# Contiguous parts of x and halves of weight units, and the place of one group of products in TensorE's order

## The diff under test

The host lays x out so that each of its four parts is one contiguous block of 512 KB, and the first unit and the last three so that each half is one contiguous block; before, each row of 4 KB of a part of x was 16 KB from the next, and each row of a half 8 KB from the next. The bytes, their destinations, their semaphores and the order of the transfers are the same. In TensorE's order slab 4 of `gate_c` and the second level's products now come ahead of `mix`.

```diff
--- before.py
+++ after.py
@@ -303,12 +303,16 @@
         @block.sync
         def _(sp):
 
+            def half_unit(u, e):
+
+                return wall[u][e * 64:e * 64 + 64, :].rearrange("q (r d) -> (q r) d", r=2)
+
             for n, (first, after) in enumerate(X_PARTS):
-                sp.dma_start(xin[:, first:after, :], x_t[:, first:after, :]).then_inc(slice_in[n], 16)
+                sp.dma_start(xin[:, first:after, :], x_t[n].rearrange("p (k t) -> p k t", t=T)).then_inc(slice_in[n], 16)
                 if n == 0:
-                    sp.dma_start(ring[:, 0, 0:D], wall[0][:, 0:D]).then_inc(part_in, 16)
+                    sp.dma_start(ring[:, 0, 0:D], half_unit(0, 0)).then_inc(part_in, 16)
                 elif n == 3:
-                    sp.dma_start(ring[:, 0, D:2 * D], wall[0][:, D:2 * D]).then_inc(raw_in[0], 16)
+                    sp.dma_start(ring[:, 0, D:2 * D], half_unit(0, 1)).then_inc(raw_in[0], 16)
 
             lent_free = [None, None, None, (unit_done, end("kv")), (s["v_t"], HEADS), (s["lv_t"], 2 * HEADS),
                          (s["lv_p"], 2 * HEADS), (s["s_mm"], 2 * (NC - 1)),
@@ -324,8 +328,8 @@
                 if u < NU - LATE:
                     sp.dma_start(places[place], wall[u]).then_inc(raw_in[place], 16)
                 else:
-                    sp.dma_start(places[place][:, 0:D], wall[u][:, 0:D]).then_inc(slice_in[u - (NU - LATE)], 16)
-                    sp.dma_start(places[place][:, D:2 * D], wall[u][:, D:2 * D]).then_inc(raw_in[place], 16)
+                    sp.dma_start(places[place][:, 0:D], half_unit(u, 0)).then_inc(slice_in[u - (NU - LATE)], 16)
+                    sp.dma_start(places[place][:, D:2 * D], half_unit(u, 1)).then_inc(raw_in[place], 16)
                 if u == 1:
                     sp.dma_start(const[:, :], const_d).then_inc(s["const_in"], 16)
             sp.wait_ge(s["y_out"], 1)
@@ -682,10 +686,9 @@
             level_corrections(0, 32)
             pool_weights()
             quarters_back()
-            gate_c([3])
+            gate_c([3, 4])
+            level_products(1, 64)
             mix()
-            level_products(1, 64)
-            gate_c([4])
             q_features()
             gate_c([5])
             level_corrections(1, 64)
@@ -1681,7 +1684,11 @@
     ]
     parts += [rows_of(w1[:, n * D:(n + 1) * D]) for n in range(FFN // D)]
     parts.append(rows_of(w2))
-    return np.concatenate(parts, 0).reshape(NU, 2, P, D).transpose(0, 2, 1, 3).reshape(NU, P, 2 * D)
+    units = np.concatenate(parts, 0).reshape(NU, 2, P, D)
+    wall = units.transpose(0, 2, 1, 3).reshape(NU, P, 2 * D).copy()
+    for u in [0] + list(range(NU - LATE, NU)):
+        wall[u] = units[u].reshape(P, 2 * D)
+    return wall
 
 
 def _cols(a):
@@ -1741,7 +1748,7 @@
         bias = np.concatenate([gm_bs[:, at:at + OWN].T, np.zeros((P - OWN, 4), f32)], 0)
         window = padded[core * OWN:core * OWN + T]
         own = {
-            "x_t": window.T.reshape(KT, P, T).transpose(1, 0, 2),
+            "x_t": window.T.reshape(KT // 2, 2, P, T).transpose(0, 2, 1, 3).reshape(KT // 2, P, 2 * T),
             "x_own": halves(window[T - OWN:]),
             "ws_d": ws.reshape(P, 4 * OWN),
             "const_d": _constants(core),
```

## The program it belongs to

```python
def hybrid_mixer(h, w_in, ...):
    z = h @ w_in
    ...
    o = gated_delta_rule(heads(q), heads(k), heads(v), g, beta)      # needs a triangular solve per chunk
    ...
    u, vg = jnp.split(jax.nn.gelu(gm_in, approximate=False), 2, axis=-1)
    vg = layernorm(vg, gm_ln_g, gm_ln_b)
    vc = vg.reshape(B, S // GM_CHUNK, GM_CHUNK, GM_GROUPS, GM_W // GM_GROUPS)
    ws = gm_ws * jnp.tril(jnp.ones((GM_CHUNK, GM_CHUNK), gm_ws.dtype))
    mixed = jnp.einsum('gts,bnsgc->bntgc', ws, vc) + gm_bs.T[:, :, None]
    c = u * mixed.reshape(B, S, GM_W)
    ...
    merged = jnp.sum(gates * proj, axis=2)
    return merged @ w_out

def reference(x, mem, ...):
    x = x + hybrid_mixer(rmsnorm(x, norm_mix[l]), ...)
    x = x + memory_cross_attention(rmsnorm(x, norm_xa[l]), mem, ...)
    x = x + squared_relu_mlp(rmsnorm(x, norm_mlp[l]), mlp_w1[l], mlp_w2[l])
    return rmsnorm(x, norm_f)
```

## Baseline

| | before |
|---|---|
| time, median of 3 runs | 328.18 us (327.8 to 328.63) |
| time of the profiled execution | 328.12 us |
| its span, slowest core | 326.3 us (cores 323.5 to 326.3) |
| TensorE busy | 303.5 us (93%) |
| VectorE busy | 144.7 us (44%) |
| ScalarE busy | 114.9 us (35%) |
| GpSimd busy | 48.2 us (15%) |
| DMA moved | 103.66 MB, mean 318 GB/s, 16010 packets |
| chain of waits by engine | PE 71%, DMA 20%, DVE 5% |

### Profiler output for the unedited kernel

How to read it: one execution, slowest core, us unless ns; L and a number is a source line. 1 busy time by engine, 2 the same in 40 slices (tenths; PEclk the granted TensorE clock), 3 DMA queues, 4 the chain that set the end, 5 groups by cost and what they waited for, 6 DMA issues and landing times.

```text
span 326.3 us, 4675 instructions; the slowest of 8 cores (323.5 to 326.3 us)
## 1 busy us (share of the span) xinstructions
PE 303.5 (93%) x1883; PEld 159.3 (49%) x1883; DVE 144.7 (44%) x346; ACT 114.9 (35%) x244; POOL 48.2 (15%) x71
## 2 busy tenths in 40 slices
PE   8999999999999998999999999999999999975673
PEld 3588888855435566555463423384733333221110
DVE  0847988996998836766562310132201101100001
ACT  1683438058987263053016532142302122000001
POOL 0000000000130389898500000000000000000000
PEclk9799999999999999999999999999999999999999
DMA  7999999999999999999999999999999999999971
GB/s 183 262 318 343 337 325 333 336 375 264 306 359 316 334 318 334 343 338 336 336 346 332 338 327 331 338 331 334 334 335 338 341 334 339 335 336 341 309 240 41
DMA packets 16010, 103.66 MB, mean 318 GB/s; under 512 B 1906, under 2 KB 2418, under 8 KB 4340
## 3 DMA queue, kind: packets, MB, share of 16 engines
q1 hardware_dynamic: 14976, 101.36, 93.2%
q10 hardware_dynamic: 1012, 2.00, 2.4%
HBM read 103.09 MB, written 0.26 MB: 317 GB/s over the span
## 4 chain that ended last, share of the span: by engine, by line
PE 71%; DMA 20%; DVE 5%; ACT 1%; issue 1%; SPq 1%; ACTq 0%; DVEq 0%
PE ps L370 25%; DMA ring<-wall 18%; PE ps L406 5%; PE ps L403 5%; PE ps L411 5%; PE ps L493 4%; PE ps L363 4%; DMA cols<-cols_d 2%; PE ps L501 2%; PE ps L538 2%; PE ps L848 2%; PE ps L870 2%; PE ps L822 2%; PE ps L855 2%; PE ps L723 1%; PE ps L530 1%
## 5 line engine op out<-in xcount | busy, mean ns | idle before, releaser
L370 PE MATMUL ps<-ring,h_last 128*64 128x512 f32 x128 | 31.6, 602 | 0.0
L370 PE MATMUL ps<-ring,lhs 128*64 128x512 f32 x120 | 27.4, 596 | 0.4 <-DVE lhs L1601 0.4
L403 PE MATMUL ps<-x_hi,w_hi 128*128 128x512 f32 x64 | 27.0, 421 | 0.3 <-ACT x_hi L964 0.3
L370 PE MATMUL ps<-ring,buf 128*64 128x512 f32 x88 | 20.8, 601 | 6.8 <-DMA ring<-wall 6.8
L406 PE MATMUL ps<-x_lo,w_hi 128*128 128x512 f32 x64 | 25.7, 401 | 0.3 <-DVE x_lo L1243 0.3
L956 POOL TENSOR_TENSOR a_conv<-tap_tmp,a_conv 128x256 f32<-128x256 f32 x30 | 23.1, 770 | 2.4
L954 POOL TENSOR_TENSOR tap_tmp<-a_feat,cols 128x256 f32<-128x256 f32 x31 | 20.6, 666 | 17.0 <-DVEq L1398 14.7
L1652 DVE TENSOR_TENSOR lhs<-ps,rows 128x512 f32<-128x512 f32 x1 | 0.7, 691 | 43.0 <-ACT rstd L1215 43.0
L1286 DVE SCALAR_TENSOR_TENSOR buf<-buf,cols 128x509 f32<-128x509 f32 (+2 forms) x24 | 18.0, 750 | 0.9
L411 PE MATMUL ps<-x_hi,w_lo 128*128 128x512 f32 x64 | 16.1, 394 | 0.0
L370 PEld LDWEIGHTS ps<-ring,buf 128*64 128x64 f32 x88 | 5.8, 136 | 20.9 <-issue 11.6
(11 more groups left out here) (311 smaller groups left out, 512.3 us busy)
## 6 DMA issues: line engine op xcount, KB each, us to landing
ring<-wall SPq DMA_DIRECT2D x62, 1024.0 KB, 22.5
buf<-wall SPq DMA_DIRECT2D x20, 1024.0 KB, 28.2
late_ring<-wall SPq DMA_DIRECT2D x6, 1024.0 KB, 27.9
ring<-wall SPq DMA_DIRECT2D x6, 512.0 KB, 25.9
buf<-x_t SPq DMA_DIRECT2D x4, 512.0 KB, 9.9
mem_buf<-wall SPq DMA_DIRECT2D x2, 1024.0 KB, 12.8
mem_buf<-mem_d ACTq DMA_DIRECT2D x1, 1024.0 KB, 11.6
buf<-wall SPq DMA_DIRECT2D x2, 512.0 KB, 27.9
```

What stands on the lines that cost most here:

```text
L370: ins = t.matmul(ps[e * 64:e * 64 + 64, bank, :], left, w[:, e * HALF:(e + 1) * HALF], start=first, stop=last)
L403: t.matmul(ps[:, n % HEADS, :], w, x_hi[:, k, :], start=k == 0, stop=False)
```

## Expected

The prediction took the DMA stream of weights to bound the kernel. With the order at 0, contiguous parts at 0.9 us and little from the end's halves, 328.2 - 0.9 = 327.3 us, range 325.5 to 328.7 us.

## Measured

The kernel now needs 0.69% less time.

| | before | after |
|---|---|---|
| time, median of 10 runs each | 328.34 us (326.91 to 330.13) | 326.12 us (325.19 to 327.58) |
| ratio after/before | | 0.9931, 95% interval 0.9908 to 0.9955 |
| span of the profiled execution, slowest core | 326.3 us | 323.6 us |
| TensorE busy | 303.5 us | 303.9 us |
| DMA moved | 103.66 MB in 16010 packets | the same |

The kernel became 2.2 us (0.69%) faster. The predicted way and range held, but the forecast gain was 0.9 us, and a change within 0.3% had been given the larger chance (0.50 against 0.40 for a gain over 0.3%). In the first comparison of the experiments many runs had cores of one die at a lower clock and are left out, so its intervals are wide.

A forecast was written before the change was run, and what follows sets the result against it.

The forecast's parts named there:

- The stream bounds the kernel, and the engines never lack work: Whole kernel: about 103 MB of weights set the time, with loads issued long before they land; busy share 1.00.
- The wait of 1.5 us, and with it the order, is worth 0: Mixed products: removing TensorE's 1.5 us wait for normalised tokens brings 0, as the last units land no sooner.
- The 11.9 us of TensorE's waits at the end: From 287 us on: TensorE waits 6.8 us for units in the ring and 5.1 us in lent places.
- A byte costs the DMA engines less when x is contiguous, worth 0.9 us: Start, 5 to 15 us: contiguous parts bring 0.9 us if the stride costs a third of 2.9 us.
- the 2.9 us: Start, 5 to 15 us: 1.0 MB less moved than at 341 GB/s, or 2.9 us.
- The rest of the slow start: Start: the remainder belongs to 4 KB packets, small transfers beside them and eight cores starting together, none of which changes.
- Little from the halves at the end: End: little expected, as halves moved 300 GB/s at share 0.81, no less per busy engine than whole units.

The follow-up runs named there:

- the first comparison of the experiments: First of the comparisons beside the kernel before, which took 330.9 us there; the contiguous layout alone measured 0.9983 in it.
- a second pair: Order of the products alone against the whole change, second comparison: 4 KB packets at the start took 233 and 210 ns.

## Afterwards

### Why the prediction was right in its way and short in its size

The main cause of the gain, where comparisons of times could tell, is the order of the products, the part that I had priced at zero. With it alone, no byte moved otherwise, the kernel took 0.9941 of the time before (0.9904 to 0.9979), and on another chip 0.9969 (0.9931 to 1.0008). The whole change measured 0.9931 and, on the chip of the 0.9941, 0.9915; the contiguous layout alone 0.9983 and 0.9994, neither clear of 1. The order (slab 4 of the gate and the second level's products ahead of the mixed ones) let TensorE pass the stretch around them, from the transposes ahead of slab 3 to the first new values, in 11.7 us instead of 14.9 us (means of 32 and 40 cores). So the range held in part by luck: the term that I had put at 0 brought 1.7 us by itself in the comparison that came out clear (331.1 to 329.4 us), against the 0.9 us of my whole sum.

**"The stream bounds the kernel, and the engines never lack work": this step failed.** I had read busy shares of 1.00 over long windows of one core as a stream that is always fed. It is fed only while TensorE frees places, and at about 127 us SyncE's next unit waits for the second level's products, 4.3 us before and 2.5 us after in the slowest core. With seven needless products put at the mixed products (6.3 us) SyncE waited 8.9 us or more for the second level's, the DMA engines went idle for 4.8 us between 130 and 150 us and the kernel took 1.0101 of the time (1.0033 to 1.0169). Even the five cores whose clock did not fall moved only 12.2 MB between 130 and 170 us, against 13.6 MB; in three others it fell ahead of the added products, and they were the slowest. With the same products put at 266 us, on another chip, it took 0.9988 (0.9956 to 1.002).

**"The wait of 1.5 us, and with it the order, is worth 0": this step failed, though not by the wait itself.** Where the clock stayed up, the cores with the wait moved 13.55 MB between 130 and 170 us and the cores of the new order 13.60 MB, a difference of 0.1 us. What I had no term for is the clock. With the old order the stretch took 13.2 us at the full clock, and 16.3 to 18.4 us in 16 of 40 cores, where the granted clock of a window of 8 us fell to between 0.50 and 0.69; these cores moved 12.73 MB, which is 2.4 us of the stream less. With the new order no core of 32 took over 13.1 us. The 11.9 us of TensorE's waits at the end are no slack for this, since bytes that are not moved at 130 us make the last units themselves later. In a core of the layout alone the products of the second level took 3.67 us at a granted clock of 0.50, against 2.07 us at 1.00. The page "TensorE: Matmul & The Clock Gate" of the Trainium skill, in "HAM oscillation — how this bites in real kernels", tells of a like chain, a wait for a transfer, longer than the waits here, after which the next products run at the lower clock; the trace agrees as to the lower clock. But in that core the clock was low ahead of a wait of only 0.29 us, so the wait is not the only trigger. Ahead of it stand products of 32 and 64 columns, which both orders have, and with the new order too the clock fell there in 5 of 32 cores, though only for about 3 us. The two moves of the new order, the gate's slab and the second level's products ahead of the mixed ones, were never made one at a time, so which of them keeps the clock up stays open.

**"A byte costs the DMA engines less when x is contiguous, worth 0.9 us": the mechanism was right, the size about right, by a guess.** That the stride costs a third of the 2.9 us was assumed (and a third is 1.0 us, not 0.9). The 768 packets of 4 KB at the start took 240 ns from rows 16 and 8 KB apart and 223 ns from contiguous ones, which is 48 x 17 ns = 0.8 us per engine; in a second pair it was 1.1 us. The rest of the slow start stays in part: 5 to 10 us still moved only 274 GB/s. The page "DMA: Bandwidth & Descriptors" of the Trainium skill lists, in "Latency and other measured facts", row pitches that are large powers of two (from 512 KB up) as slow to read, and advises to pad the pitch or to lay tiles out contiguously. The pitches here are far smaller and so is the cost, but its sign agrees.

**"Little from the halves at the end": mis-sized.** The packets of the last three units took 196 ns before and 187 ns after, about 0.5 us per engine; they stayed at 198 ns on average where only the order or only the start was changed. I had divided 300 GB/s by a share of 0.81 in one 3 us window in which most queues were already running out, and that says little of a packet's cost.

**Why the layout's 1.3 to 1.6 us did not show by itself stays open.** One reading is that a faster stream has fewer transfers on their way when TensorE comes late: on one chip the DMA engines stood idle for 1.5 us between 130 and 170 us with the layout alone, and 0.1 us with the order changed too, and there the layout took the median from 329.36 to 327.99 us. But with the layout alone on the other chip they were idle for 0.4 us only, and the times (0.9941 x 0.9994 = 0.9935 against 0.9915, interval 0.9876 to 0.9954) do not show that the parts help each other.

What stays open is how the 2.2 us of the first measurement divide. In its pair of profiles only one core of the kernel before had lost its clock, the DMA engines were idle for 0.5 us at most between 130 and 170 us in any core, and by 70 us, ahead of any effect of the order, 22.3 MB were in against 21.8 MB (medians of the cores), which is 1.5 us at 340 GB/s. In that pair the layout, or chance in the rate of the memory, had the larger share. The order came out clear only on a chip where TensorE's clock had stretches at 0.81 in every kernel and its waits for units behind 200 us were short, 1.5 to 5.1 us with the layout alone against 6.9 to 11.9 us in the kernel before of the result. That TensorE's lateness weighs more there is likely and was not tested.

### What to carry to other kernels

A DMA share near 1.00 over a long window does not mean that TensorE has slack. Look at which product the queue's next issue waits for, and put that product early: TensorE's lateness ahead of such a point can cost the stream even with 12 us of waits for data behind it. Compare the bytes moved and the length of packets as well as the busy share. Look at the granted clock of every core and not of the slowest alone. Test slack by a dummy delay of several microseconds at two places, on one chip if it can be had.

### What the runs showed of the hardware that was not expected

- The granted clock fell to between 0.50 and 0.69 (windows of 8 us) around a wait of 0.3 to 1.9 us, in 16 of 40 cores at the same place of the same order and in each of its five traces, from one core to five.
- In those 16 cores the 8 KB packets of the weights took 397 ns each between 130 and 170 us, against 383 ns in the other 24, and from 100 to 130 us no longer than theirs (396 and 397 ns); the DMA engines were idle for only 1.2 us of these 40 us.
- The same 4 KB rows into the same partitions cost the DMA engines 7% less time from a contiguous source at the start (240 to 223 ns) and 5% less at the end (196 to 187 ns).
- TensorE's clock at the start differed with the layout too: from 10 to 15 us it was 0.68 before and 1.00 after in the slowest core, and below 0.9 in 32 of 48 cores with strided x against 11 of 40 with contiguous x. That the parts of x coming sooner is the reason was not shown.
